# One PSUM bank for the context sums of all attention blocks, two alternating banks for the queries and keys made ahead

### What is the reference?

```python
def mla_branch(c_qa, c_kv, c_kr, c_z, cos, sin, q_norm_g, w_qb, kv_norm_g, w_kvb):
    b, s, _ = c_qa.shape
    q = jnp.einsum('bsr,rc->bsc', rmsnorm(c_qa, q_norm_g), w_qb).reshape(b, s, MLA_HEADS, QK_NOPE + QK_ROPE)
    q_nope, q_rope = jnp.split(q, [QK_NOPE], axis=-1)
    q_rope = apply_rope(q_rope, cos[:, :, None, :], sin[:, :, None, :])
    kv = jnp.einsum('bsr,rc->bsc', rmsnorm(c_kv, kv_norm_g), w_kvb).reshape(b, s, MLA_HEADS, QK_NOPE + V_DIM)
    k_nope, v = jnp.split(kv, [QK_NOPE], axis=-1)
    k_rope = apply_rope(c_kr, cos, sin)
    o = causal_block_attention(q_nope, q_rope, k_nope, k_rope, v)
    return o.reshape(b, s, D_MLA) * jax.nn.silu(c_z)

def hybrid_layer(x, ...):
    h = rmsnorm(x, norm_g)
    proj = jnp.einsum('bsd,dc->bsc', h, w_in)
    ...
    y_a = short_conv_branch(a_h, a_b, a_c, a_z, conv_a_w)
    y_b = ssd_branch(s_z, s_x, s_b, s_c, s_dt, conv_w, ...)
    y_c = mla_branch(c_qa, c_kv, c_kr, c_z, cos, sin, mla_q_norm_g, w_qb, mla_kv_norm_g, w_kvb)
    y = jnp.concatenate([y_a, y_b, y_c], axis=-1)
    return x + jnp.einsum('bsm,md->bsd', y, w_out)
```

### What does the change do?

All 24 blocks put their context sums into bank 4. Bank 5 becomes a second bank for the queries and keys: from the seventh of a layer on they alternate between 5 and 6, and each waits for the copy of the one before last (the seventh and eighth still for the one before). The first context product of a block waits until VectorE has divided the sums of the block before it (`"n"`), where it waited for the one before that.

```diff
+        def prep_bank(n):
+            return 6 if n < 6 or n % 2 else 5
...
                 n = preps.index(x)
                 if n >= 1:
-                    on.wait_ge(*prep_ok.at(l, *preps[n - 1]))
+                    on.wait_ge(*prep_ok.at(l, *preps[n - (2 if n >= 8 else 1)]))
...
-                        ins = pe.matmul(ps[6][:, :], lhsT=wqb[:, kc * 768 + h * 128: kc * 768 + (h + 1) * 128],
+                        ins = pe.matmul(ps[prep_bank(n)][:, :], lhsT=wqb[:, kc * 768 + h * 128: kc * 768 + (h + 1) * 128],
...
-                    ins = pe.matmul(ps[6][:, :], lhsT=wkk[:, h * 128:(h + 1) * 128], rhs=kvn[:, i * 512:(i + 1) * 512],
+                    ins = pe.matmul(ps[prep_bank(n)][:, :], lhsT=wkk[:, h * 128:(h + 1) * 128], rhs=kvn[:, i * 512:(i + 1) * 512],
...
-                    if place[p] == 0 and bi >= 2:
-                        on.wait_ge(*yc_ok.at(l, bi - 2, "n"))
+                    if place[p] == 0 and bi >= 1:
+                        on.wait_ge(*yc_ok.at(l, bi - 1, "n"))
...
-                            ins = pe.matmul(ps[4 + bi % 2][:, t * 66:t * 66 + 65], lhsT=PT(p)[:, c:c + 128], rhs=VA(kt, h),
+                            ins = pe.matmul(ps[4][:, t * 66:t * 66 + 65], lhsT=PT(p)[:, c:c + 128], rhs=VA(kt, h),
```

More of the change, by code:

```diff
@@ L1074, in first @@
                         on.wait_ge(*qk_mm.at(l, last_of[x[1] - 4]))
-                    dve.tensor_tensor(out=QT(x[1]), in0=ps[6][:, :], in1=rope[:, qb * 512:(qb + 1) * 512],
+                    dve.tensor_tensor(out=QT(x[1]), in0=ps[prep_bank(preps.index(x))][:, :], in1=rope[:, qb * 512:(qb + 1) * 512],
                                       op=ALU.mult).then_inc(*prep_ok.did(l, *x))
@@ L1081, in first @@
                     dve.tensor_copy(out=KT(l, h)[64:128, i * 512:(i + 1) * 512],
-                                    in_=ps[6][64:128, :]).then_inc(*prep_ok.did(l, *x))
+                                    in_=ps[prep_bank(preps.index(x))][64:128, :]).then_inc(*prep_ok.did(l, *x))
             def attention(l):
@@ L1101, in finish @@
                     h, qb = blocks[bi]
-                    po = ps[4 + bi % 2][:, 0:264].rearrange("p (t e) -> p t e", e=66)
+                    po = ps[4][:, 0:264].rearrange("p (t e) -> p t e", e=66)
                     o3 = o.rearrange("p (t e) -> p t e", e=64)
```

### What does the profiler show before the change?

One profiled execution on the slowest core, in us unless ns is written; L12 is line 12 of the kernel. 1 busy time (PEld: TensorE's weight loads), 2 busy tenths in 40 slices (PEclk: granted clock), 3 DMA queues, 4 the chain that ended last, 5 costly groups with the idle time before them and its releaser, 6 DMA issues.

```text
span 1073.7 us, 17903 instructions; the slowest of 8 cores (1066.5 to 1073.7 us)
## 1 busy us (share of the span) xinstructions
PE 873.0 (81%) x6032; PEld 467.7 (44%) x6032; DVE 641.8 (60%) x992; ACT 587.2 (55%) x1082; POOL 157.0 (15%) x159
## 2 busy tenths in 40 slices
PE   1889889888576688888999988988867568888895
PEld 0344445435343355554445444534434335555442
DVE  0578756652999444543657465754499845453366
ACT  2521566564466488884331156756346648888333
POOL 1100000305842000001000000032585000000000
PEclk9989999999887799999999999999988879999998
DMA  8951201200005630007593022020001472000035
GB/s 168 261 70 28 30 12 24 30 1 1 1 1 79 193 123 2 2 2 140 140 155 44 11 30 31 4 31 1 1 1 18 63 223 92 2 1 2 1 125 189
DMA packets 44231, 62.57 MB, mean 58 GB/s; under 512 B 3872, under 2 KB 23472, under 8 KB 44080
## 3 DMA queue, kind: packets, MB, share of 16 engines
q1 hardware_dynamic: 23984, 42.82, 13.6%
q0 software_dynamic: 20160, 18.61, 12.9%
HBM read 63.25 MB, written 16.79 MB: 75 GB/s over the span
## 4 chain that ended last, share of the span: by engine, by line
PE 56%; DVE 14%; ACT 12%; issue 12%; SPq 3%; DMA 2%; DVEq 1%; ACTq 0%
PE psa L333 20%; PE psa L646 10%; ACT xn_sb L840 5%; PE psa L574 5%; PE psa L540 4%; ACT scr_sb L840 3%; PE psa L429 3%; SPq L1273 2%; PE psa L440 2%; DVE scr_sb L931 2%; DMA xT_sb<-xT 2%; PE psa L556 2%; PE psa L561 2%; PE psa L589 2%; DVE scr_sb L973 1%
## 5 line engine op out<-in xcount | busy, mean ns | idle before, releaser
L333 PE MATMUL psa<-xn_sb,ring 128*128 128x512 bf16 (+1 forms) x1216 | 280.2, 389 | 5.5 <-ACT scr_sb L694 3.7
L333 PEld LDWEIGHTS psa<-xn_sb,ring 128*128 128x128 bf16 (+1 forms) x1216 | 121.3, 101 | 153.4 <-issue 23.4
L840 ACT ACTIVATE xn_sb<-psa 128x1024 bf16<-128x1024 f32 (+2 forms) x160 | 139.3, 894 | 44.5 <-PE psa L574 27.7
L676 ACT ACTIVATE xn_sb<-xT_sb 128x512 bf16<-128x512 f32 x96 | 59.8, 630 | 104.6 <-DVE xT_sb L1144 83.9
L646 PE MATMUL psa<-yT_sb,ring 128*128 128x512 bf16 x512 | 113.5, 383 | 1.9 <-DVE yT_sb L1120 1.9
L931 DVE SCALAR_TENSOR_TENSOR scr_sb<-scr_sb,vec_sb 128x1024 f32<-128x1024 f32 x72 | 92.1, 1283 | 36.2 <-ACT scr_sb L722 31.2
L1177 POOL DMA_DIRECT2D ring<-w_in x14 | 12.4, 889 | 536.8 <-PE psa L333 247.6
L840 ACT ACTIVATE scr_sb<-psa 128x1024 bf16<-128x1024 f32 (+1 forms) x80 | 71.5, 894 | 18.5 <-PE psa L574 10.8
L646 PEld LDWEIGHTS psa<-yT_sb,ring 128*128 128x128 bf16 x512 | 50.3, 99 | 63.4 <-issue 4.4
L574 PE MATMUL psa<-xn_sb,scr_sb 128*128 128x512 bf16 x240 | 70.0, 364 | 9.6 <-ACT xn_sb L840 5.1
L574 PE MATMUL psa<-xn_sb,ring 128*128 128x512 bf16 x240 | 66.1, 346 | 13.4 <-ACT xn_sb L840 8.1
(11 more groups left out here) (157 smaller groups left out, 1478.9 us busy)
## 6 DMA issues: line engine op xcount, KB each, us to landing
xT_sb<-xT SPq DMA_DIRECT2D x64, 256.0 KB, 10.2
x1T<-xT_sb SPq DMA_DIRECT2D x32, 256.0 KB, 4.2
xT_sb<-x1T SPq DMA_DIRECT2D x32, 256.0 KB, 10.5
outT<-xT_sb SPq DMA_DIRECT2D x32, 256.0 KB, 2.4
ring<-w_in POOLq DMA_DIRECT2D x6, 1024.0 KB, 19.2
ring<-w_in POOLq DMA_DIRECT2D x6, 768.0 KB, 7.8
ring<-w_out POOLq DMA_DIRECT2D x4, 1024.0 KB, 13.8
ring<-w_in POOLq DMA_DIRECT2D x2, 896.0 KB, 8.5
```

The lines of the kernel that those rows point to most:

```text
L333: ins = pe.matmul(ps[psi][0:m, :], lhsT=W(s, kc, c0, m), rhs=XN(tb, kc), start=kc == 0, stop=kc == 7)
L676: act.activation(out=XN(tb, c), in_=XT(c, tb * 512, 512), func=AF.Square).then_inc(*sq_ok.did(n, tb, c))
L840: act.activation(out=PT(p)[:, 0:w], in_=psa[:, (p % 2) * 1024:(p % 2) * 1024 + w], func=AF.Exp, scale=scale).then_inc(*p_act.did(l, p))
```

### What were the times without the change?

| | before |
|---|---|
| time, median of 3 | 1076.89 us |
| profiled execution | 1075.63 us |
| its span on the core shown | 1073.7 us |
| TensorE matmuls busy | 873.0 us (81%) |
| VectorE busy | 641.8 us (60%) |
| ScalarE busy | 587.2 us (55%) |
| stretch 440 to 480 us (attention, layer 0): TensorE, VectorE, ScalarE | 33.71, 19.70, 32.92 us |
| attention's exponentials (L840), all | 139.3 + 71.5 us |

### What did the forecast say?

It took neither engine as saturated in attention, where TensorE and ScalarE hand tiles to each other. Its terms, 1076.9 + 12 + 2 - 4, gave 1087 us; it forecast 1086 us, range 1074 to 1096.

### What happened to the run time?

The edit cost 0.63% of the run time.

The changed kernel takes 1083.96 us (median; before 1076.89 us): ratio 1.0063, 95% interval 1.0038 to 1.0089. It is slower by 7 us, under one per cent. The medians are over seven runs of each kernel; the ratio leaves out one run of each in which the cores of one die had a lower granted clock, and the mean of the other six moved by 6.8 us. The profiled execution took 1079.58 us.

What follows compares the result with a forecast made beforehand.

Steps and rivals of the forecast that it cites:

- The queries' place: After a head's first block, query evacuation delays the division; context products start late, costing 1.0 us each, 12 us in all.
- ScalarE's stock: In the attention loop, probabilities ScalarE has ready hide about 0.2 us of the 1.2 us wait after a head's first block.
- its strongest way to the other side: At block boundaries ScalarE, two steps ahead, absorbs waits; most of 11.5 us kept, 4 us lost: 1069 us; no chance given.
- The keys' place: In the block making keys, the fourth copy precedes the division; of 11.5 us of removed waits only 4 us is kept.
- The other boundaries: At the remaining block boundaries, 24 of them, context products may lose 0.1 us each: 2 us.

### Why was the prediction right, and by which terms?

**The main cause.** The change trades two kinds of TensorE waits. It adds 21.4 us of waits in which the first context product of a block stands still until VectorE has divided the sums of the block before, since both blocks now share a bank (23 places in two layers, core 1). It removes 14.3 us of waits of the key products (11.5 for the copy of the key before, 2.8 for the copy of the queries). The difference is 7.1 us; measured were 7.07 us in the median and 6.6 us in the attention stretch, mean of eight cores (6.0 on core 1). Two smaller changes on core 1 nearly cancel: waits for the exponentials grew by 2.0 us, waits for VectorE's copies of the values shrank by 2.4. Each half was also seen alone: with one context bank and the keys left in one bank the kernel took 1105.09 us beside 1079.35 us before, and with two banks for the keys and both context banks kept it took 1063.35 us.

**The queries' place: right.** The prediction said that after a head's first block the evacuation of the queries stands ahead of the division, and that this costs 1.0 us in 12 places, 12 us. The waits there are 0.83 to 1.11 us (0.60 at the very first), 11.1 us in both layers. It came this close partly by luck: the 1.2 us read from one place is more than the 0.93 us that they are on average, and the 0.2 us taken off for ScalarE's stock made up for it. With these queries made a step earlier in five of six heads, the attention stretch was 4.9 us shorter, as much as the waits fell (4.7 us). Not all came back, since waits of 0.36 to 0.69 us stay.

**ScalarE's stock: wrong, and small.** The prediction let the probabilities that ScalarE has ready, up to two steps of them, hide 0.2 us of each wait, and its strongest way to the other side, 1069 us, let them absorb most. With the shared context bank alone 24.4 us of waits made the stretch 26.5 us longer, so nothing was hidden. Only when the keys of the changed kernel were made a step earlier did a part not show: the waits for the division fell by 7.0 us and the stretch by 4.5, while the waits for the exponentials grew by 2.4.

**The keys' place: right in kind, undersized.** The prediction kept 4 of the 11.5 us read from the key products' waits, because the fourth key copy stands ahead of the division. The 4 isn't worked out from anything: by the reason given, that the context product starts about where it did, nearly nothing would be kept. In numbers: two banks for the keys, with both context banks kept, shortened the stretch by 15.8 us, more than the 11.5 (the 2.8 us of waits for the queries' copy had been left out of the sum). The division behind the fourth copy then takes back 1.00 us in each of 10 places. Net 5.8 us, not 4. By the waits alone it is 14.3 - 10 = 4.3.

**The other boundaries: wrong, and small.** Predicted 2 us for 24 places. On core 1 only one of them, in layer 0, shows a wait, of 0.26 us; at the others the division is done before the context product could start.

**The sum.** 11.1 + 0.3 - 5.8 = 5.6 us against a measured 7.07, where the prediction had 12 + 2 - 4 = 10 (its sum is 1087 us, its forecast 1086 us). By the waits alone it is 11.1 + 0.3 - 4.3 = 7.1. All three terms of the prediction erred toward a larger loss. The clock doesn't make the loss: in the part of attention in which it was 0.99 to 1.00 before and after, from the fourth block's division to the last one's, core 1 lost 5.9 us in both layers. In the first four blocks it was lower, 0.89 before and 0.79 to 0.84 after, so what the change did there can't be separated from it.

**How the halves combine.** With one context bank alone the stretch changed by +26.5 us, with two key banks alone by -15.8, with both by +6.6, which is 4 less than the sum. 2.6 us of this are seen: with the keys in one bank the wait after them is 1.26 us, with two banks 1.00, in ten places. The rest isn't resolved; the kernel with key banks alone used another pair of banks and left the queries in one.

The Trainium skill, "Perfetto Trace Analysis", section "Optimizing Tensor Performance", says that independent groups of products should rotate through PSUM banks, so that the evacuation of one overlaps the products of the next. This case agrees for both groups: taking the rotation from the context sums cost 26.5 us of the stretch, giving it to the keys brought 15.8 us.

### What carries over to other kernels?

A bank moved from one rotation (a set of banks that successive results take in turn) to another is a trade of waits: for each group of results, find in the timeline when the next product could start and when the evacuation of the one before would end, with what stands ahead of it in the evacuating engine's fixed order. A bank that is idle in just those steps (here that of the transposes) is better than one taken from a live rotation: the keys in two banks gave 1063.35 us that way (1079.35 before), and 1083.96 us in this change (1076.89 before). Where two engines hand tiles to each other in short steps, count such waits at their full length.

### What had not been expected of the hardware

Here a wait of TensorE passes into the stage at slightly more than its length, though the kernel lets ScalarE run up to two steps ahead: with one context bank alone 24.4 us of new waits gave 26.5 us, and with two key banks alone 14.3 us of removed waits gave 15.8 us. The waits are of core 1 and the stretch is a mean of eight, but on core 1 alone, behind the fourth block's division and at a clock of 0.99 to 1.00, it is alike: 19.8 us of new waits gave 21.5 us, 11.4 us of removed ones 12.7 us. Why it is more than the length isn't shown. Before the change TensorE was busy 33.7 and ScalarE 32.9 of 40 us there, so both had idle time, and it didn't absorb the waits.

The totals of cores scatter more than the stage does. In the changed kernel's profiled execution the cores' spans run from 1070.5 to 1078.0 us with mean clocks of 0.935 to 0.948, while the attention stretch is 137.8 to 139.3 us in layer 0 and 138.0 to 138.6 us in layer 1 on all eight; an effect of 4 us was readable in the stretch and hardly in the total.
